# Final merge of a mixture-of-experts block: eight places for the pairs of expert rows, outputs staged in the x1 rows

## The edit

`ye` gets eight entries instead of four: four as before, two over `raw` and two over the new tile `ye_w`, which lies in the place of `w_hi` and `w_lo`. SyncE issues all eight pair loads without a wait between them. ScalarE's unused squares go to `ye[t][:, 0, :]`; VectorE scales a tile's x1 rows in place; and the stores leave from there, issued by SyncE behind all loads, no longer by ScalarE.

```diff
--- before.py
+++ after.py
@@ -103,6 +103,11 @@
 
 
         raw = sb("raw", [P, RAW, CHUNK])
+        over_w = ExitStack()
+        part[0] = over_w
+        ye_w = sb("ye_w", [P, 2, 2, D])
+        over_w.close()
+        part[0] = ctx
         w_hi = sb("w_hi", [P, SPLIT, UNIT], F32R)
         w_lo = sb("w_lo", [P, SPLIT, UNIT], F32R)
         ident = sb("ident", [P, P])
@@ -271,7 +276,10 @@
         ye_a = sb("ye_a", [P, FB // 2, 2, D])
         sb("between", [P, RAW, CHUNK])
         ye_b = sb("ye_b", [P, FB // 2, 2, D])
+        ye_raw = raw[:, :, :].rearrange("p (k a) n -> p k a n", a=2)
+
         ye = [(ye_a, ye_b)[k // 2][:, k % 2, :, :] for k in range(FB)]
+        ye += [v[:, k, :, :] for v in (ye_raw, ye_w) for k in range(2)]
         p3.close()
 
 
@@ -333,7 +341,7 @@
         f_gain = sem("f_gain")
         f_sum, f_sq, f_ms, f_std, f_rstd, f_out = (
             sem(n) for n in ("f_sum", "f_sq", "f_ms", "f_std", "f_rstd", "f_out"))
-        f_stored = [sem(f"f_stored{k}") for k in range(FB)]
+        f_stored = sem("f_stored")
 
         block = ctx.enter_context(nc.Block())
 
@@ -505,7 +513,7 @@
                 sp.dma_start(x1_rows[t], x1_d[t * P:(t + 1) * P, :]).then_inc(f_x[t], 16)
 
             def load_pairs(t):
-                sp.dma_start(ye[t % FB], yd[2 * t * P:2 * (t + 1) * P, :].rearrange("(p a) n -> p a n", a=2))\
+                sp.dma_start(ye[t], yd[2 * t * P:2 * (t + 1) * P, :].rearrange("(p a) n -> p a n", a=2))\
                     .then_inc(f_y[t], 16)
 
             for t in range(NT - FB):
@@ -518,12 +526,13 @@
 
             sp.wait_ge(m_yfree, n + (E + 1))
             apart(sp)
-            for t in range(FB):
+            for t in range(NT):
                 load_pairs(t)
-            for t in range(FB, NT):
-
-                sp.wait_ge(f_stored[t % FB], 16)
-                load_pairs(t)
+            for t in range(NT):
+                sp.wait_ge(f_out, t + 1)
+                apart(sp)
+                sp.dma_start(out[t * P:(t + 1) * P, :], x1_rows[t]).then_inc(f_stored, 16)
+            sp.wait_ge(f_stored, 16 * NT)
 
 
         @block.gpsimd
@@ -1023,15 +1032,10 @@
 
 
             for t in range(NT):
-                k = t % FB
                 act.wait_ge(f_sum, 2 * t + 2)
-                act_fn(ye[k][:, 0, :], x1_rows[t], ACT.Square, accum_out=fst[:, t, 0:1]).then_inc(f_sq, 1)
+                act_fn(ye[t][:, 0, :], x1_rows[t], ACT.Square, accum_out=fst[:, t, 0:1]).then_inc(f_sq, 1)
                 act.wait_ge(f_ms, t + 1)
                 act_fn(fst[:, t, 2:3], fst[:, t, 1:2], ACT.Sqrt).then_inc(f_std, 1)
-                act.wait_ge(f_out, t + 1)
-                act.dma_start(out[t * P:(t + 1) * P, :], ye[k][:, 1, :]).then_inc(f_stored[k], 16)
-            for k in range(FB):
-                act.wait_ge(f_stored[k], 16 * (NT // FB))
 
 
         @block.vector
@@ -1517,7 +1521,7 @@
             def add_pair(t, a):
                 if a:
                     dve.wait_ge(f_sum, 2 * t + 1)
-                stt(x1_rows[t], ye[t % FB][:, a, :], wts[:, t, a:a + 1], x1_rows[t], ALU.mult, ALU.add)\
+                stt(x1_rows[t], ye[t][:, a, :], wts[:, t, a:a + 1], x1_rows[t], ALU.mult, ALU.add)\
                     .then_inc(f_sum, 1)
 
             for t in range(NT + 1):
@@ -1535,7 +1539,7 @@
                     dve.wait_ge(f_std, t)
                     nc.vector.reciprocal(fst[:, t - 1, 3:4], fst[:, t - 1, 2:3]).then_inc(f_rstd, 1)
                     dve.wait_ge(f_rstd, t)
-                    stt(ye[(t - 1) % FB][:, 1, :], x1_rows[t - 1], fst[:, t - 1, 3:4], gfin[:, :], ALU.mult, ALU.mult)\
+                    stt(x1_rows[t - 1], x1_rows[t - 1], fst[:, t - 1, 3:4], gfin[:, :], ALU.mult, ALU.mult)\
                         .then_inc(f_out, 1)
```

## The computation

```python
x = x + y                                  # x1
h2 = rms_norm(x, norm_ffn[l])
x = x + hier_moe(h2, ...)                  # each token: x1 + w0 * y_expert0 + w1 * y_expert1
return rms_norm(x, norm_final)

def rms_norm(x, g):
    return x * rsqrt(mean(x * x, axis=-1) + EPS) * g
```

## Where the time went without the edit

| | |
|---|---|
| time, median of 3 (lowest to highest) | 2466.82 us (2466.0 to 2467.54) |
| time of the profiled execution | 2469.59 us |
| its span in the profile | 2468.1 us |
| busy over the span: PE, DVE, ACT, POOL | 91%, 73%, 54%, 10% |
| the last yb eviction ends | about 2382 us |
| first pair load issued by SyncE | 2388.44 us |
| DMA rate, 2390 to 2400 and 2400 to 2410 us | 403 and 424 GB/s |
| DMA rate, 2410 to 2460 us, by tens | 278, 352, 398, 329, 145 GB/s |

### One profiled run, no edit

One profiled execution on the slowest core, in us unless ns is written; L12 is line 12 of the kernel. 1 busy time (PEld: TensorE's weight loads), 2 busy tenths in 40 slices (PEclk: granted clock), 3 DMA queues, 4 the chain that ended last, 5 costly groups with the idle time before them and its releaser, 6 DMA issues.

```text
span 2468.1 us, 32113 instructions
## 1 busy us (share of the span) xinstructions
PE 2254.2 (91%) x10226; PEld 1847.0 (75%) x10226; DVE 1799.9 (73%) x2065; ACT 1337.2 (54%) x1623; POOL 247.8 (10%) x338
## 2 busy tenths in 40 slices
PE   5999999996899999999399999999999999999950
PEld 4888878884788887887378888888888888888840
DVE  4588865324388967322789889888889898898957
ACT  4122253233322234222278888888888888888842
POOL 1000000000000000000111322212111111111100
PEclk9999999998999999999599999999999999999975
DMA  8333324325533322432799999999999999999967
GB/s 239 85 102 100 96 91 151 115 72 194 143 97 91 103 86 94 171 108 98 286 325 379 372 353 380 353 390 376 415 402 393 389 390 373 369 382 385 359 266 295
DMA packets 210596, 608.86 MB, mean 247 GB/s; under 512 B 15000, under 2 KB 130524, under 8 KB 150494
## 3 DMA queue, kind: packets, MB, share of 16 engines
q1 hardware_dynamic: 192382, 531.12, 59.0%
q0 software_dynamic: 16992, 68.51, 8.6%
q10 hardware_dynamic: 1152, 8.39, 0.9%
HBM read 569.28 MB, written 45.49 MB: 249 GB/s over the span
## 4 chain that ended last, share of the span: by engine, by line
PE 80%; DMA 8%; DVE 6%; ACT 3%; issue 3%; DVEq 0%; POOL 0%; POOLq 0%; ACTq 0%; SPq 0%
PE ps L1555 25%; PE ps L1557 25%; PE ps L1556 25%; DMA raw<-in_exp_w 5%; PE ps L1550 3%; ACT w_hi L971 1%; DMA ye_a<-yd 1%; DVE xT_lo L1427 1%; DVE hid L1436 1%; DVE act_lo L1096 0%; DMA result<-ye_b 0%; PE ps L1694 0%; PE ps L1674 0%; DVE x_in L1108 0%; DVE raw_more L1520 0%
## 5 line engine op out<-in xcount | busy, mean ns | idle before, releaser
L1555 PE MATMUL ps<-w_hi,xT_hi 128*128 128x512 f32 x1024 | 406.9, 397 | 8.0 <-DVE w_lo L1449 6.3
L1557 PE MATMUL ps<-w_hi,xT_lo 128*128 128x512 f32 x1024 | 401.3, 392 | 0.0
L1556 PE MATMUL ps<-w_lo,xT_hi 128*128 128x512 f32 x1024 | 400.2, 391 | 0.0
L1051 DVE TENSOR_TENSOR w_lo<-raw,w_hi 128x1024 fp32r<-128x1024 f32 x176 | 208.8, 1220 | 231.8 <-ACT w_hi L769 231.2
L1555 PE MATMUL ps<-act_hi,w_hi 128*128 128x512 f32 x896 | 353.9, 395 | 8.4 <-DVE w_lo L1051 8.4
L1449 DVE TENSOR_TENSOR w_lo<-raw_high,w_hi 128x1024 fp32r<-128x1024 f32 x256 | 308.0, 1223 | 71.1 <-ACT w_hi L971 58.4
L1556 PE MATMUL ps<-act_lo,w_hi 128*128 128x512 f32 x896 | 350.6, 391 | 0.0
L1557 PE MATMUL ps<-act_hi,w_lo 128*128 128x512 f32 x896 | 350.6, 391 | 0.0
L769 ACT ACTIVATE w_hi<-raw 128x1024 fp32r<-128x1024 f32 x176 | 180.4, 1056 | 293.1 <-PE ps L1557 293.1
L1449 DVE TENSOR_TENSOR w_lo<-raw_more,w_hi 128x1024 fp32r<-128x1024 f32 x256 | 309.5, 1222 | 33.5 <-ACT w_hi L971 22.3
L1449 DVE TENSOR_TENSOR w_lo<-raw,w_hi 128x1024 fp32r<-128x1024 f32 x256 | 304.5, 1220 | 23.2 <-ACT w_hi L971 9.8
(11 more groups left out here) (275 smaller groups left out, 3126.7 us busy)
## 6 DMA issues: line engine op xcount, KB each, us to landing
raw<-in_exp_w SPq DMA_DIRECT2D x128, 1024.0 KB, 14.9
raw_more<-in_exp_w SPq DMA_DIRECT2D x128, 1024.0 KB, 16.9
raw_high<-in_exp_w SPq DMA_DIRECT2D x128, 1024.0 KB, 15.2
raw<-in_w_in SPq DMA_DIRECT2D x56, 1024.0 KB, 5.5
raw<-in_w_out SPq DMA_DIRECT2D x32, 1024.0 KB, 5.1
x_in<-in_x SPq DMA_DIRECT2D x8, 1024.0 KB, 12.3
mid<-in_x POOLq DMA_DIRECT2D x2, 4096.0 KB, 14.3
x_d<-mid POOLq DMA_DIRECT2D x8, 1024.0 KB, 5.3
```

The lines of the kernel that those rows point to most:

```text
L1051: tt(w_lo[:, s, :], raw[:, c % RAW, j * UNIT:(j + 1) * UNIT], w_hi[:, s, :].bitcast(F32), ALU.subtract).then_inc(lo_ready, 1)
L1555: mm(out_, s_hi, m_hi, start=start, stop=False)
L1556: mm(out_, s_hi, m_lo, start=False, stop=False)
L1557: return mm(out_, s_lo, m_hi, start=False, stop=stop)
```

## Timing with the edit

New time over old: 0.9961, so close to no change.

| | before | after |
|---|---|---|
| time, median of 6 runs each (lowest to highest) | 2466.36 us (2465.15 to 2467.54) | 2456.44 us (2455.52 to 2458.46) |
| ratio after to before, 95% interval | | 0.9961 (0.995 to 0.9972) |
| profiled execution: time, span | 2469.59, 2468.1 us | 2455.52, 2454.0 us |
| first pair load issued | 2388.44 us | 2384.07 us |
| from there to the end of the span | 79.7 us | 69.9 us |

A forecast was written before the change was run, and what follows sets the result against it. VectorE was taken to set the merge's pace where data is at hand, with pair waits from tile 4. Gains of 6.8 + 2.3 = 9.1 us, taken as 8.8, gave 2458.0 us, range 2456.0 to 2461.5.

The forecast's parts named there:

- Main cause: Merge from tile 4 on: pair loads wait for landed stores, idling VectorE 3.1 and 2.2 us and shorter; these waits go.
- the small waits: VectorE in the merge, tiles 0 to 3: short waits within 7.41 us a tile, taken as 7.13 without them.
- the forecast's reason: Pair loads in the merge: with eight places VectorE's waits for pairs from tile 4 on go.
- pace without waits: VectorE in the merge: 7.13 us a tile; the three large steps alone are 7.05.
- the first gain: Merge up to scaling of tile 6: it starts at 2449.1 in place of 2455.9, 6.8 us earlier.
- The last tile: Square of tile 7 hides beneath scaling of tile 6; the last step shrinks from 5.4 to about 3.1 us, 2.3 more.
- the landing of the last pair: Pair loads in one queue: all landed by about 2431, while tile 7 needs its pair near 2446.
- 40 us of transfer: Pair loads in the merge: 16.8 MB at 424 GB/s takes 40 us.
- Its way to a slower kernel: Eight queued loads share DMA engines; first pair 20 us late or more, time about 2478 us; slower given 0.03.
- The end: End of the merge: the last store takes about 4.4 us to the end of the span, as before.
- held back 0.3 us: End of the merge: gain taken as 8.8 us, not 9.1, for small delays of store 7 behind store 6.
- the backlog of stores: SyncE's queue in the merge: stores queue behind the loads, but the backlog of four is drained by about 2445.

## Review

### Why the prediction was right

The forecast was 2458.0 us, from 2456.0 to 2461.5; measured were 2456.44 us, against 2466.36 before. Below, the merge is the stretch from the first pair load to the end of the span, 79.7 us before and 69.9 after in one profiled execution of each, and a place is a buffer for one tile's pairs of expert rows. The steps of the forecast:

**Main cause: loads no longer wait for stores.** The forecast said that from tile 4 on VectorE waited for pairs because each load was issued only when the store that emptied its place had landed, and that up to scaling 6 this and the small waits were worth 6.8 us. The traces give 49.6 us from the scaling of tile 0 to that of tile 6 before and 42.7 after, 6.9 us less; of this, 6.1 us were VectorE's waits for pairs, and none is left. The cause was tried by itself: with four places and ScalarE's stores in both kernels, and only the staging in the x1 rows added, so that Square and not a landed store released a place, the merge fell from 77.6 to 70.0 us and the pair waits from 7.3 us to none.

**Eight places were the forecast's reason, and one of two that suffice.** The forecast wrote that the waits go with eight places. Eight places alone, with outputs written over the pairs and stored by ScalarE as before, do take all pair waits away (merge 73.8 us, before 79.7). But four places with the outputs staged in the x1 rows do so as well (70.3 us, the full change 69.9). The change removes the dependency twice over.

**The small waits on Square.** Eight places alone leave ScalarE waiting for each scaling ahead of its next Square. VectorE then waits 0.2 to 0.5 us for each Square, and 44.3 us lie between scalings 0 and 6 in place of 42.7. So of the 6.9 us up to scaling 6 the freed loads gave 5.3 and the freed ScalarE the other 1.6. The forecast's pace without waits, 7.13 us a tile, was measured as 7.11. It did not follow from the lengths that the forecast listed: three steps of 2.35 us and two of 0.15 add up to 7.35. In the trace the instruction behind each long step starts some 0.08 us ahead of that step's recorded end (a scaling of 2.35 us at 2401.80, the next add at 2404.07), and three of these a tile account for the difference. With 7.35 the first gain would have been 5.5 us in place of 6.8.

**The last tile.** The forecast said that Square of tile 7 would hide beneath the scaling of tile 6, and that the step between the last two scalings would shrink from 5.4 to about 3.1 us. It is 2.88 us. This gain belongs to ScalarE's order alone: with the kernel before and only Square put ahead of the store, the step fell to 3.20 us, while with eight places and the old order it stayed at 5.42. But on its own it brought the merge only from 79.7 to 77.6 us, since VectorE then waited 7.3 us for pairs and not 6.1. Square first alone saved 2.0 us and eight places alone 5.9, both together 9.7: the two gains are whole only together.

**Order and sharing of transfers.** The forecast put the landing of the last pair some 42.6 us behind the first issue (2431 less 2388.4), in order. Its own 40 us of transfer from the first issue end at 2428.4; it had no term for the rest. Its way to a slower kernel was that eight queued loads would share the engines, so that the first pair landed late. The first pair was no later: scaling 0 started 17.7 us behind the first load, before 17.9. The pairs landed in order, the last one 43.1 us behind the first issue (issued at 2387.8, 39.4 us to landing). That is close by luck as much as by the sum, and it did not matter: VectorE came to that pair 12.4 us later (the forecast had 15). Nor does it matter that the stores moved behind the loads: with the stores on ScalarE's own queue, running beside the loads, the merge took 70.1 us. A load then lands later (pair 7 at 47.9 us from its issue) and still 3.7 us ahead of its need. The Trainium skill, in "DMA: Bandwidth & Descriptors", section "Queues, rings and completion order", says that each DMA engine takes the descriptors of one ring in order and goes round robin between the queues that have work. The traces agree: behind the loads in SyncE's queue the first four stores took 18.3 us (median), on a queue of their own 11.6 us, at the cost of the loads.

**The end.** The forecast kept the last store at its price and held back 0.3 us for store 7 behind store 6. From the start of the last scaling to the end it is 6.66 us, before 6.76: nothing of that delay shows, and the backlog of stores, which the forecast had drained 56.6 us behind the first pair load, was gone 55.2 us behind it (store 4 issued at 2432.7, landed after 6.6 us).

**Sum.** 6.9 up to scaling 6 + 2.55 in the last step + 0.1 at the end + 0.15 up to scaling 0 (a part that lay between 17.4 and 18.0 us over the kernels run, so spread) = 9.7 us in the merge; the medians moved by 9.9. The forecast had 6.8 + 2.3 and took 0.3 off, so it was 1.1 us short: half of that is the last step, 0.25 us more than forecast, and the 0.3 us held back. That the profiled spans lie 14.1 us apart is not the change's: 4.4 us of it lie ahead of the first pair load. In the seven profiled kernels of this study, which are alike up to there, that load was issued anywhere from 2383.98 to 2388.44 us, the earliest in a kernel that changed only ScalarE's order in the merge.

### What to carry to other kernels

Look at what releases a buffer, not only at how many there are. Where a result is staged in the place that its input was loaded into, the next load waits for a whole store; staging it in another tile that is dead by then frees the place at its last reader, and here four buffers then did what eight did. And an engine that waits to issue a store is late for its next compute step: put the compute first, or issue from an idle queue. Look for the loss in the last tile above all, where no other tile's work hides it: here it was 2.5 us there and 0.2 to 0.5 us on each tile before.

### What the runs showed of the hardware

- Two gains on one path need not add: putting Square ahead of the store and nothing else gave the last step 2.2 us and lost 0.7 us of it in longer pair waits.
- With loads in SyncE's queue and stores in ScalarE's at once, the rate was 423 to 426 GB/s (each ten microseconds from 2400 to 2430, the changed kernel with its stores moved to ScalarE's queue), where loads alone had 426 to 437 (2390 to 2420, the changed kernel). The queue that a transfer stood in decided when it landed, and hardly how much moved.
